# Two-layer hybrid trunk with experts: weight units split in place, a ring of six high parts, and a new order of units and small operations

### What does this kernel compute?

```python
def swiglu(h, w_gate, w_up, w_down):
    return (jax.nn.silu(h @ w_gate) * (h @ w_up)) @ w_down

def moe_swiglu(h, router, we_gate, we_up, we_down):
    logits = (h @ router).astype(F32)
    top_val, top_idx = lax.top_k(logits, TOP_K_EXPERTS)
    gates = jax.nn.softmax(top_val, axis=-1)
    dense_gate = jnp.sum(jax.nn.one_hot(top_idx, N_EXPERTS, dtype=F32) * gates[..., None], axis=-2)
    out = jnp.zeros_like(h)
    for e in range(N_EXPERTS):
        out = out + dense_gate[..., e:e + 1].astype(h.dtype) * swiglu(h, we_gate[e], we_up[e], we_down[e])
    return out
```

### What was edited?

- `w_lo` goes. A second view of every landing place (`raw_lo`, `masks_lo`, `rows_lo`, `h_slot_lo`, `late_lo`) has type fp32r and the same memory; DVE writes the low part there, over the landed unit. PE reads low parts from the landing place.
- `w_hi` has six places (`SPLIT_SLOTS` 3 to 6), so `split_hi` of unit u waits for PE's use of unit u-6.
- A landing place is free when PE has used the unit, so SP's loads wait for `unit_used` in place of `lo_ready`.
- Wide and narrow jobs have their own unit order, and every small operation its own unit number, four units or more after the unit that it depends on.
- Wide: gate and up sums of a whole width (1024 columns) are turned at once into banks 6 and 7 (four turns for seven; the last, 512 columns, into bank 0), and silu and product are made in place in `gate_s`; odd turned widths lie in `y_hi` and `y_lo`. The last width's up sums go to bank 1.
- Narrow: gate and up sums are copied 1024 columns at once; four chunks of activations have a place in place of two; unit ("down", 2, 1) is now split, so two units are taken whole and 40 split.
- `y_high` and `y_low` stand after split 4, scatters after units 5 and 10 into banks 4 and 5 (before: after 2 and 5, banks 6 and 7); the slots of the next job are turned later; the silu and product of a narrow job's last chunk and the split of the gathered rows move into the start of the next pass.

The diff's core:

```diff
-RAW_SLOTS, SPLIT_SLOTS = 8, 3
+RAW_SLOTS, SPLIT_SLOTS = 8, 6
...
-WIDE_TURN_AFTER = {0: 8, 1: 11, 2: 17, 3: 20, 4: 29, 5: 32, 6: 37}
-NARROW_TURN_AFTER = {0: 9, 1: 10, 2: 17, 3: 18, 4: 29, 5: 30, 6: 37}
-PRODUCT_AT = {c: WIDE_TURN_AFTER[c - 1] + 3 if c % 2 else JOB_UP[c // 2] + 2 for c in range(FF_CHUNKS)}
-SCATTER_AFTER, SLOTS_TURN_AFTER = (2, 5), 8
-GATHER_AFTER, WIDE_GATHER_AFTER = 20, 36
+WIDE = job_units("G0 U0 G1 U1 D0 D1 G2 U2 G3 U3 D2 D3 D4 D5 D6")
+NARROW_JOB = job_units("G0 U0 G1 U1 G2 D0 D1 U2 G3 U3 D2 D3 D4 D5 D6")
+Y_AT, SCATTER_AFTER, SCATTER_ADD_AT = 4, (5, 10), (9, 14)
+WIDE_SILU_AT, WIDE_PRODUCT_AT = (8, 17, 27, 33), (11, 20, 31, 35)
+WIDE_TURN_AFTER, WIDE_PARTS_AT = (12, 20, 32, 36), (16, 25, 36, 40)
+WIDE_SLOTS_AFTER, WIDE_SLOTS_AT, NARROW_GATHER_AFTER = 25, 29, 38
+GATE_COPY_AT, UP_COPY_AT = (7, 15, 25, 34), (11, 19, 31, 36)
+NARROW_TURN_AFTER = (11, 11, 20, 21, 31, 32, 37)
+PAIR_SILU_AT, PAIR_PARTS_AT = (15, 16, 24, 25, 35, 36), (16, 17, 25, 26, 36, 37)
+NARROW_SLOTS_AFTER, NARROW_SLOTS_AT, WIDE_GATHER_AFTER = 26, 30, 39
+LAST_SILU_AT, GATHERED_AT = 1, 2
...
-WHOLE = [JOB.index(u) for u in (("down", 2, 1), ("down", FF_CHUNKS - 1, 0), ("down", FF_CHUNKS - 1, 1))]
+WHOLE = [NARROW_JOB.index(("down", FF_CHUNKS - 1, h)) for h in range(2)]
...
+        def landing(name, cols, stack=ctx):
+            with ExitStack() as shared:
+                low = sb(f"{name}_lo", cols, F32R, stack=shared)
+            return sb(name, cols, stack=stack), low
...
-        w_lo = sb("w_lo", SPLIT_SLOTS * UNIT, F32R)
...
+        def weight_parts(s, k, lo=0, n=BANK, width=BANK, job=None):
+            a = k * width + lo
+            hi = (s % SPLIT_SLOTS) * UNIT + a
+            return w_hi[:, hi:hi + n], low_place(s, job)[:, a:a + n]
...
             def load(n, s, dst_cols, parts, src):
...
-                    sp.wait_ge(lo_ready, n - distance + 1)
+                    sp.wait_ge(unit_used, n - distance + 1)
...
-            def load_units(weights, n0, m0, own, before, begin=0):
+            def load_units(weights, n0, units, begin=0):
...
+                    sp.wait_ge(unit_used, n0 + (i - len(SLOT_ORDER) + 1))
...
             def split_lo(s, job=None, split=None):
...
-                v.tensor_tensor(slot(w_lo, ring % SPLIT_SLOTS, cols), raw_place(s, job)[0][:, 0:cols],
-                                slot(w_hi, ring % SPLIT_SLOTS, cols), ALU.subtract).then_inc(lo_ready, 1)
+                v.tensor_tensor(low_place(s, job)[:, 0:cols], raw_place(s, job)[0][:, 0:cols],
+                                slot(w_hi, s % SPLIT_SLOTS, cols), ALU.subtract).then_inc(lo_ready, 1)
...
+            def silu_turned(c, done):
+                act.wait_ge(pair_turned, done + (c + 1))
+                if c:
+                    act.wait_ge(pair_ready, done + c)
+                nc.scalar.activation(narrow_silu, ps[:, 6 + c % 2, 0:BANK // 2], ACT.Silu).then_inc(silu_t_ready, 1)
...
+                def copy_sums(kind, m, dst, bank, ready):
+                    n = 2 * BANK if m < WIDTH_UNITS else BANK
+                    act.wait_ge(unit_used, n0 + (last_of(NARROW_JOB, kind, m) + 1))
+                    if m:
+                        act.wait_ge(pair_turned, done + min(2 * m, FF_CHUNKS - 2))
+                    nc.scalar.activation(dst[:, 0:n], ps_all[:, bank * BANK:bank * BANK + n], ACT.Copy).then_inc(ready, 1)
...
+                for i in range(JOB_UNITS):
+                    if i in NARROW_SPLIT and (last or i >= 3):
+                        split_hi(MOE_AT + i, job, n0 + (i - SPLIT_SLOTS + 1))
+                    if last == "wide" and i == 0:
+                        gathered_high(job, narrow=True)
+                    if last == "narrow" and i == LAST_SILU_AT:
+                        silu_turned(FF_CHUNKS - 1, done - FF_CHUNKS)
+                    if last == "narrow" and i == GATHERED_AT:
+                        gathered_high(job, narrow=True)
+                    if last and i == Y_AT:
                         y_high(job)
```

More of the change, by code:

```diff
@@ L97, with job_units @@
 WIDTH_UNITS = FF_CHUNKS // 2
-def job_units():
+def job_units(order):
     units = []
[L103 to L108, removed]
-    return units
-JOB = job_units()
-JOB_GATE, JOB_UP = ({m: max(i for i, u in enumerate(JOB) if u[:2] == (kind, m)) for m in range(WIDTH_UNITS + 1)} for kind in ("gate", "up"))
@@ L114 @@
-WIDE_TURN_AFTER = {0: 8, 1: 11, 2: 17, 3: 20, 4: 29, 5: 32, 6: 37}
-NARROW_TURN_AFTER = {0: 9, 1: 10, 2: 17, 3: 18, 4: 29, 5: 30, 6: 37}
-PRODUCT_AT = {c: WIDE_TURN_AFTER[c - 1] + 3 if c % 2 else JOB_UP[c // 2] + 2 for c in range(FF_CHUNKS)}
-SCATTER_AFTER, SLOTS_TURN_AFTER = (2, 5), 8
-GATHER_AFTER, WIDE_GATHER_AFTER = 20, 36
+    for step in order.split():
+        kind, m = {"G": "gate", "U": "up", "D": "down"}[step[0]], int(step[1])
+        n = 4 if kind != "down" and m < WIDTH_UNITS else 2
+        units += [(kind, m, h) for h in range(n)]
@@ L124 @@
-PAIR_SPLITS = len(WIDE_SPLIT) + len(NARROW_SPLIT)
+WHOLE = [NARROW_JOB.index(("down", FF_CHUNKS - 1, h)) for h in range(2)]
+NARROW_SPLIT = [i for i in range(JOB_UNITS) if i not in WHOLE]
+PAIR_SPLITS = JOB_UNITS + len(NARROW_SPLIT)
 LAYER_UNITS = len(IN_UNITS) + len(OUT_UNITS)
@@ L380, in by_halves, with wide_done @@
             return t.rearrange("p (g b n) -> p g b n", g=2, b=2)
[L382 to L389 removed]
+        def wide_done(passes):
+            return FF_CHUNKS + (WIDTH_UNITS + 1) * (passes - 1)
         def pair_heads(k):
@@ L467, in _, with load_job @@
             for i in range(len(SLOT_ORDER)):
-                load(MOE_AT + i, MOE_AT + i, UNIT, *job_source(i, *first))
-            def load_job(job, n0, m0, own, before):
+                load(MOE_AT + i, MOE_AT + i, UNIT, *job_source(NARROW_JOB[i], *first))
+            def load_job(job, n0, units):
                 e = sp.value_load(jobs_i[0:1, bass.ds(job, 1)], min_val=0, max_val=EXPERTS - 1)
-                load_units([ins[w][bass.ds(e, 1), :, :].rearrange("a r c -> (a r) c") for w in ("l1_we_gate", "l1_we_up", "l1_we_down")],
-                           n0, m0, own, before)
@@ L651, in wide_pass, with silu @@
             def wide_pass(n0, passes, job):
-                for i in range(len(JOB)):
-                    split_hi(MOE_AT + i, job, i, n0 + reuse(i, WIDE_SPLIT, NARROW_SPLIT))
-                    if i == 2:
+                done = wide_done(passes)
+                def silu(m):
+                    act.wait_ge(unit_used, n0 + (last_of(WIDE, "gate", m) + 1))
+                    if m in (1, 2):
+                        act.wait_ge(act_turned, done + m)
+                    n = 2 * BANK if m < WIDTH_UNITS else BANK
+                    nc.scalar.activation(wide_product(m), ps_all[:, 0:n], ACT.Silu).then_inc(silu_done, 1)
```

419 lines of the change are left out of this document (209 added, 210 removed).

### What does the profiler show before the change?

One profiled execution on the slowest core, in us unless ns is written; L12 is line 12 of the kernel. 1 busy time (PEld: TensorE's weight loads), 2 busy tenths in 40 slices (PEclk: granted clock), 3 DMA queues, 4 the chain that ended last, 5 costly groups with the idle time before them and its releaser, 6 DMA issues.

```text
span 1474.6 us, 18041 instructions
## 1 busy us (share of the span) xinstructions
PE 1379.6 (94%) x6767; PEld 1106.7 (75%) x6767; DVE 1109.1 (75%) x869; ACT 919.1 (62%) x748; POOL 22.8 (2%) x25
## 2 busy tenths in 40 slices
PE   6999999999999678998999998999999899999896
PEld 5887888888788556667678876778887677887764
DVE  4666554445566779888879899879889887989985
ACT  4454443343444558777757778767777866778773
POOL 0001000000000300000000000000000000000000
PEclk9999999999999889999999999999999999999999
DMA  9743655555554679999999999999999999999960
GB/s 365 276 137 114 218 196 177 194 185 162 173 174 141 234 267 367 402 374 402 395 360 368 353 371 379 393 363 384 356 364 382 373 406 363 371 345 369 380 269 29
DMA packets 137516, 440.00 MB, mean 298 GB/s; under 512 B 7136, under 2 KB 21472, under 8 KB 137184
## 3 DMA queue, kind: packets, MB, share of 16 engines
q1 hardware_dynamic: 136432, 435.75, 79.5%
q10 hardware_dynamic: 1008, 3.15, 0.6%
HBM read 437.82 MB, written 1.05 MB: 298 GB/s over the span
## 4 chain that ended last, share of the span: by engine, by line
PE 74%; DVE 15%; ACT 5%; issue 4%; DMA 0%; POOL 0%; POOLq 0%; DVEq 0%; ACTq 0%
PE ps_all L1294 17%; PE ps_all L1296 17%; PE ps_all L1295 17%; DVE w_lo L804 12%; PE ps_all L1625 4%; ACT w_hi L544 4%; PE ps_all L1653 4%; PE ps_all L1635 3%; PE ps_all L1654 3%; PE ps_all L1657 2%; PE ps_all L1658 2%; PE ps_all L1697 1%; PE ps_all L1567 1%; DVE x_sb L1083 1%; DVE rows_sb L815 1%
## 5 line engine op out<-in xcount | busy, mean ns | idle before, releaser
L804 DVE TENSOR_TENSOR w_lo<-raw,w_hi 128x2048 fp32r<-128x2048 f32 (+1 forms) x265 | 595.7, 2265 | 217.9 <-ACT w_hi L544 217.5
L544 ACT ACTIVATE w_hi<-raw 128x2048 fp32r<-128x2048 f32 (+1 forms) x265 | 497.7, 1895 | 222.7 <-PE ps_all L1296 184.6
L1657 PE MATMUL ps_all<-w_lo,job_hi 128*128 128x512 f32 x560 | 234.6, 419 | 49.6 <-DVE w_lo L804 44.5
L1658 PE MATMUL ps_all<-w_hi,job_hi 128*128 128x512 f32 x560 | 223.9, 400 | 0.0
L1294 PE MATMUL ps_all<-w_lo,h_all 128*128 128x512 f32 (+2 forms) x512 | 198.7, 388 | 10.7 <-DVE w_lo L804 5.5
L1296 PE MATMUL ps_all<-w_hi,h_all 128*128 128x512 f32 (+2 forms) x512 | 195.8, 382 | 0.0
L1295 PE MATMUL ps_all<-w_hi,h_all 128*128 128x512 f32 (+2 forms) x512 | 195.7, 382 | 0.0
L1657 PEld LDWEIGHTS ps_all<-w_lo,job_hi 128*128 128x128 f32 x560 | 107.9, 193 | 105.2 <-DVE w_lo L804 77.4
L804 DVE TENSOR_TENSOR w_lo<-masks,w_hi 128x2048 fp32r<-128x2048 f32 x72 | 163.3, 2287 | 16.7 <-ACT w_hi L544 16.6
L544 ACT ACTIVATE w_hi<-masks 128x2048 fp32r<-128x2048 f32 x72 | 137.0, 1914 | 37.7 <-PE ps_all L1296 23.4
L1294 PE MATMUL ps_all<-w_lo,job_hi 128*128 128x512 f32 x336 | 133.5, 397 | 0.0
(11 more groups left out here) (242 smaller groups left out, 1670.7 us busy)
## 6 DMA issues: line engine op xcount, KB each, us to landing
raw<-in_l_we_gate SPq DMA_DIRECT2D x64, 1024.0 KB, 7.5
raw<-in_l_we_up SPq DMA_DIRECT2D x64, 1024.0 KB, 7.8
raw<-in_l_we_down SPq DMA_DIRECT2D x64, 1024.0 KB, 7.2
masks<-in_l_we_gate SPq DMA_DIRECT2D x40, 1024.0 KB, 7.8
masks<-in_l_we_down SPq DMA_DIRECT2D x24, 1024.0 KB, 7.3
raw<-in_l_w_in SPq DMA_DIRECT2D x24, 912.0 KB, 6.7
h_slot<-in_l_we_up SPq DMA_DIRECT2D x16, 1024.0 KB, 6.5
rows_sb<-in_l_we_up SPq DMA_DIRECT2D x16, 1024.0 KB, 6.7
```

Of the source, the lines that this page charges most:

```text
L544: nc.scalar.activation(slot(w_hi, ring % SPLIT_SLOTS, cols), place[:, 0:cols], ACT.Copy).then_inc(hi_ready, 1)
L804: v.tensor_tensor(slot(w_lo, ring % SPLIT_SLOTS, cols), raw_place(s, job)[0][:, 0:cols], slot(w_hi, ring % SPLIT_SLOTS, cols), ALU.subtrac ...
L1657: mm(dst, job_part(job_hi, kk), lo, start=kk == 0, stop=False)
L1658: last = mm(dst, job_part(job_hi, kk), hi, start=False, stop=kk == KT - 1)
```

### What were the times without the change?

| | |
|---|---|
| median of three runs | 1478.09 us (1476.39 to 1478.2) |
| profiled execution, its own time | 1476.46 us |
| its span | 1474.6 us |
| granted TensorE clock, mean | 0.987 |
| PE busy | 1379.6 us (94%) |
| DVE busy | 1109.1 us (75%) |
| ACT busy | 919.1 us (62%) |
| read from HBM | 437.82 MB, 298 GB/s over the span |

### Faster or slower?

New time over old: 0.9581, so faster.

| | before | after |
|---|---|---|
| median | 1477.24 us (1475.48 to 1478.2) | 1414.91 us (1414.61 to 1416.26) |
| profiled execution, its own time | 1476.46 us | 1414.79 us |
| its span | 1474.6 us | 1413.0 us |
| granted TensorE clock, mean | 0.987 | 0.986 |

The change makes the kernel 4.2% faster: the ratio is 0.9581, with a 95% interval of 0.9565 to 0.9598. The forecast was 1421 us.

The account below looks back on a forecast made before the run. A circle of waits among PE, ACT and DVE through the ring of three was taken to bound narrow passes; 728 + 3 x 225.7 + 12.7 = 1417.8 us span, + 1.9 + 1.6 gave 1421 us, range 1398 to 1454 us.

Parts of the forecast that it names:

- Narrow pass: Each narrow pass after the change: 104.5 us with DVE the bound; 103 to 106 us would show it right.
- the walk from T to unit 39: Narrow pass from T, when PE ends the wide pass: DVE reaches unit 39's low part at T + 92.0 us.
- PE's floor: PE's own work in a narrow pass after the change: 97.4 us.
- Wide pass: Each wide pass: PE's work stays, DVE's stays below 121 us, so 121.2 us.
- First two passes: First two MoE passes: ACT goes on at once with six places; ends at 626 and 728 us, gain 24.6 us.
- Price of the in-place subtract: DVE's subtract writing over the landed unit: cost taken as unchanged, bounds -5% and +5% of 2.21 us.
- 0 to 500 us: Mixers and dense part: 0 to -3 us, taken as 0.
- SP and DMA: Loads wait for PE's use, losing 14.4 us at the start; transfers fit narrowly, last landing 1361 or 1399 us.
- rival (a): DMA takes over as the bound, at 372 GB/s: 1458 us; chance 12%.
- Rival (b): PE takes over because the walk overstates DVE; narrow passes need 98 us, total 1395 us; chance 10%.
- (c): Half the stalls remain, ACT and DVE waiting for each other around pairs: narrow passes 110 us, total 1449 us; 8%.
- (d): Slower: the silu and product exchange becomes the bound, 2.29 us for each of 35 pairs, 1501 us; chance 5%.

Follow-up runs that it names:

- run 4: Changed kernel, but in narrow passes DVE subtracts only 1024 of 2048 columns and PE reads that half twice; 1405.01 us, ratio 0.9507.
- run 10: Changed kernel with a third unit of each narrow job, (down, 4, 1), taken whole in float32; 1424.49 us, ratio 0.9643.
- run 5: Changed kernel, but from the second expert on each load brings 512 KB in place of 1024, engines' work kept; 1409.87 us, ratio 0.9550.
- run 9: Changed kernel with 60 more long-met wait instructions at the start of PE's program; 1412.40 us, ratio 0.9562.
- run 6: Changed kernel, with MoE-stage loads after the 14th waiting for PE's use two units later; 1423.71 us, ratio 0.9632.
- run 7: Changed kernel with units 8 to 13 of each wide pass loaded two PE units later; 1416.09 us, ratio 0.9590.
- run 1: Kernel before with only the new storage (low parts in place, `w_hi` of six, loads waiting for `unit_used`), old order kept; 1462.16 us, ratio 0.9895.
- run 3: Changed kernel with a ring of four, last chunk's silu and product and the gathered rows' split one split earlier; 1432.66 us, ratio 0.9701.
- run 8: Changed kernel with 16 more long-met wait instructions at the start of PE's program; 1417.34 us, ratio 0.9595.

### Why was the prediction right, and where it was off?

**Narrow pass: right in the main mechanism, 3.3 to 3.7 us too long.** I forecast 104.5 us with DVE as the bound, and 103 to 106 as the sign of being right; it is 100.8 to 101.2. Subtracts at their old price with the ring's stalls gone is what the waits show (0.7 us of 11.0 left), and run 4 shows that DVE's rate costs 4 us. The step that was off is the walk from T to unit 39. In the trace T is 847.3. DVE ended unit 2 at 846.1 (first of the rows under run 10), T - 1.2, where the walk has T + 0.1. From there to the end of unit 39's low part it took 90.0 us for 91.9: 37 subtracts of 2.20 us, and small operations of 8.6 us where I had 10.1. So that low part was ready at 936.1, T + 88.8, not T + 92.0. The 1 us for hand-offs isn't there either. Against this PE took the low part up only at 937.0, 0.9 us after it was ready, because PE was itself behind: its last wait for a low part is unit 31's, and from 916.6 it runs 31.5 us unbroken (9 split units of 1.82, three turned pairs of 1.73, the gather 2.7 and two whole units 6.9 make 31.2). DVE as the bound to the end of the pass was wrong, as run 10 shows from the other side.

**PE's floor: right.** 97.4 us forecast, 97.0 measured (run 4).

**Wide pass: right for the code, wrong for the pass.** 121.2 us forecast; the first takes 121.3 by its window. By starts it is 122.3 before, 122.0 after, and 121.7 to 122.0 behind a jump that nothing disturbs (runs 5 and 9). The second and third lose 3.8 and 2.1 us at the loop's start (by starts, 125.8 and 124.1 against 122.0). No step of the prediction had PE's own code among what the DMA engines bring. Three pairs were forecast at 677.1 us and took 1400.2 - 725.8 = 674.4. That this is so close is luck: by their windows the narrow passes came out 9.4 us shorter than forecast, and the wide ones 6.7 us longer.

**First two passes: right.** Ends at 625.4 and 725.8 for 626 and 728 (the terms of the forecast add up to 625.1 and 727.0). ACT went on at once at the start (high parts of five units in a row from 514.90), and SP stood 14.4 us for the first place, as forecast; the small operations of the job tables still hold PE for 3.84 us at 531.

**Price of the in-place subtract: right.** 2.285 us, no difference from 2.29 within the trace's last digit.

**0 to 500 us: 1 us gained, 0 forecast** (first matmul of the MoE stage 516.8 for 518.0). This is no clear gain: in runs 4 to 7 and 10, with the same code ahead of it, that matmul starts between 517.0 and 518.6. The end after the last unit: 12.8 for 12.7.

**SP and DMA: right that they fit, a little too fast.** The passes from the second on get 402 to 407 GB/s, so 405 was met there, but the second and third wide one get 378 and 383. The last load lands at 1377.7 us where I had 1361 at 405 GB/s and 1399 at 387, still ahead of its turn, and rival (a) didn't come: ACT waits for a landing once, 0.4 us. The Trainium skill (DMA: Bandwidth & Descriptors, Where 436 GB/s comes from) has the HBM side bind at about 358 GB/s a core; the windows of 100 us and more at 402 to 407 GB/s lie above it. That the transfers don't bound narrow passes is shown by run 5. That they nearly do is shown by run 4 and run 6: two places less cost 9 us, 7 of them in the second pass, where I had counted the lost 14.4 us as covered.

**The sum.** 1417.8 us of span forecast, 1413.0 measured: 0.6 us from the first pass, 1.6 from the second, 2.7 from the pairs, less 0.1 at the end. Rival (b), PE takes over at 98 us, was in part true: PE does in the last third of a narrow pass. Rivals (c) and (d) didn't come: DVE waits for no silu in the narrow pass; ACT's waits for the pairs' products are 3.4 us, and ACT has the time.

### What carries over to other kernels?

When three engines hand work round a ring, the ring's depth and the distance at which small operations stand behind the work they need have to be laid out for each other: six places with the old order gave 15 us, four places with the new order 29 to 45, both 62. Before costing a faster engine's pass as "one engine's rate to the end plus a tail", look which engine is behind in each part of the pass: taking a unit's work from DVE, busy 99%, and giving PE 1.6 us for it made the pass 1.2 us longer, because it fell where PE was late. And when the DMA queues are kept full, a loop's jump is a place of its own: what is taken for PE's code comes through the same engines, and a few instructions more or fewer ahead of the loop moved this kernel by 2 to 5 us.

### What did the runs show of the hardware?

- **Code behind data.** The execution has 58 packets of 16 KB of an instruction queue, on the DMA engines that carry the loads. They are taken for PE's code, since PE's gap moves and goes when only PE's program is moved. At the first jump of the loop two of them start 5.8 us apart with the loads at 404 GB/s, and 3.1 us with half loads and the same code of PE. The loads aren't all: it is 5.1 us in the kernel before, 7.2 in run 1, and 0.3 us with the code moved by 60. In the kernel after, the second packet starts 2.9 and 2.8 us after the body's first matmul and PE stands, 2.38 and 2.32 us from start to start; 3.34 with the code moved by 16 instructions; none with 60, though at one jump it starts 2.8 us after the first matmul there too. The Trainium skill (Advanced Engine Details and Errata, ISA Cache) describes cache lines of 16 KB, 256 instructions, two of them, with 128 KB on TensorE; the packets here, 16 KB too, agree with the lines, and how many of them PE holds no run shows. That 16 instructions took 3 matmuls from the head, not 8, isn't explained.
- **The clock after a gap.** Behind the first such gap TensorE runs 3.4 us at the 1.2 GHz level (granted clock 0.53, matmuls 0.43 us apart), behind the second, of the same length, it doesn't (1.00). PE was busy for 30.00 and 29.98 of the 30 us ahead of them. Runs 3, 4, 6, 7 and 8 show the same, slow behind the first gap and not behind the second; run 10 is slow behind both, and run 1 isn't behind a gap of 2.94 us. So the length of the gap doesn't decide it. What does stays open.
- **Writing over an operand cost nothing here.** 2.285 us for 128 x 2048 written over the first operand, in float32 read and fp32r written, against 2.29 us into a place of its own.
- **More than 400 GB/s over 100 us.** A core alone kept 402 to 407 GB/s through passes of 100 and 121 us, with loads of 1 MB that landed mostly 10 to 15 us after their issue (8.2 us in the earlier trace rows). The Trainium skill (HBM Reference, Specifications) says that a core streaming alone measures well above its share of 358 GB/s; the runs agree.
